# Computing the second mixer's long filter in the first stage and passing it through DRAM

**Profile.** How to read it: one execution, slowest core, us unless ns; L and a number is a source line. 1 busy time by engine, 2 the same in 40 slices (tenths; PEclk the granted TensorE clock), 3 DMA queues, 4 the chain that set the end, 5 groups by cost and what they waited for, 6 DMA issues and landing times. The chain is left out here.

```text
span 2328.8 us, 30049 instructions
## 1 busy us (share of the span) xinstructions
PE 2079.4 (89%) x11530; PEld 1665.7 (72%) x11530; DVE 1251.4 (54%) x1909; ACT 921.4 (40%) x1463; POOL 31.9 (1%) x50
## 2 busy tenths in 40 slices
PE   6899789899999999757999877899999889999995
PEld 2344357688888857527999764899999767777774
DVE  2235264555355334445775314566547577788875
ACT  2111057333133220304554113744433367677764
POOL 0300000000000000000000000000000000000000
PEclk8999899999999999878999888999999889999997
DMA  9882030223223274103554240045535388999995
GB/s 383 222 267 87 36 127 1 91 91 123 86 91 111 79 315 141 51 18 109 187 201 174 90 167 19 3 164 183 214 124 181 112 320 330 342 334 344 344 345 200
DMA packets 62295, 396.27 MB, mean 170 GB/s; under 512 B 7088, under 2 KB 15408, under 8 KB 20464
## 3 DMA queue, kind: packets, MB, share of 16 engines
q1 hardware_dynamic: 56336, 382.52, 45.5%
q0 software_dynamic: 3776, 10.24, 1.8%
q10 hardware_dynamic: 2080, 2.10, 0.3%
HBM read 377.66 MB, written 17.17 MB: 170 GB/s over the span
## 5 line engine op out<-in xcount | busy, mean ns | idle before, releaser
L1947 DVE TENSOR_TENSOR own_w_low<-ring,own_w_high 128x1024 fp32r<-128x1024 f32 (+1 forms) x240 | 308.1, 1327 | 86.1 <-ACT own_w_high L1895 85.8
L1895 ACT ACTIVATE own_w_high<-ring 128x1024 fp32r<-128x1024 f32 (+1 forms) x240 | 262.8, 1141 | 113.9 <-DMA ring<-in_up 55.7
L2361 PE MATMUL bank<-h_act,ring 128*128 128x256 f32 (+1 forms) x784 | 250.2, 478 | 12.2 <-PEq L2228 4.9
L2361 PEld LDWEIGHTS bank<-h_act,ring 128*128 128x128 f32 x784 | 154.1, 199 | 109.1 <-issue 93.3
L878 PE MATMUL bank<-h_high_ffn,w_high_ffn 128*128 128x256 f32 x704 | 201.4, 286 | 8.2 <-DVE h_low_ffn L438 4.1
L879 PE MATMUL bank<-h_low_ffn,w_high_ffn 128*128 128x256 f32 x704 | 201.1, 286 | 0.0
L880 PE MATMUL bank<-h_high_ffn,w_low_ffn 128*128 128x256 f32 x704 | 201.0, 285 | 0.0
L871 DVE TENSOR_TENSOR w_low_ffn<-ring,w_high_ffn 128x1024 fp32r<-128x1024 f32 (+1 forms) x120 | 159.0, 1327 | 74.2 <-ACT w_high_ffn L868 74.2
L868 ACT ACTIVATE w_high_ffn<-ring 128x1024 fp32r<-128x1024 f32 (+1 forms) x120 | 137.0, 1145 | 139.7 <-PE bank L880 139.7
L572 DVE RECIPROCAL scr<-scr 128x512 f32<-128x512 f32 (+2 forms) x31 | 81.7, 2635 | 170.0 <-ACT scr L550 170.0
L1809 PE MATMUL bank<-own_w_high,own_x_high 128*128 128x512 f32 (+1 forms) x384 | 149.6, 390 | 14.5 <-DVE own_w_low L1947 13.8
(11 more groups left out here) (356 smaller groups left out, 4239.6 us busy)
## 6 DMA issues: line engine op xcount, KB each, us to landing
ring<-in_up SPq DMA_DIRECT2D x132, 1024.0 KB, 5.1
ring<-in_down SPq DMA_DIRECT2D x48, 1408.0 KB, 7.0
work<-in_ada SPq DMA_DIRECT2D x26, 1024.0 KB, 15.0
ada_more<-in_ada SPq DMA_DIRECT2D x22, 1024.0 KB, 13.2
ring<-in_in_e SPq DMA_DIRECT2D x12, 1024.0 KB, 11.5
ring<-in_in_c SPq DMA_DIRECT2D x12, 1024.0 KB, 4.9
ring<-in_up0a SPq DMA_DIRECT2D x11, 1024.0 KB, 4.9
ring<-in_up0b SPq DMA_DIRECT2D x11, 1024.0 KB, 5.0
```

Of the source, the lines that this page charges most:

```text
L1895: act.activation(s.w_high[:, c % BUFFERS, a * w:(a + 1) * w], m.slot(c)[:, a * w:(a + 1) * w], ACT.Copy)\
L1947: dve.tensor_tensor(s.w_low[:, c % BUFFERS, a * w:(a + 1) * w], m.slot(c)[:, a * w:(a + 1) * w], s.w_high[:, c % BUFFERS, a * w:(a + 1) * ...
L2361: last = pe.matmul(bank[:, 0:tokens], w[:, j * P:(j + 1) * P], m.h[:, j, 0:tokens], start=(j == 0), stop=(j == KT - 1))
```

**Timings so far.**

| what | value |
| --- | --- |
| time, median of 3 runs | 2333.66 us |
| the profiled execution, its own time | 2330.61 us |
| span of the profiled execution | 2328.8 us |
| PE busy | 2079.4 us, 89% |
| DVE busy | 1251.4 us, 54% |
| ACT busy | 921.4 us, 40% |
| moved by DMA | 396.27 MB, mean 170 GB/s |

**Task.**

```python
def hyena_filter(length, w1, b1, w2, b2, w3, b3, w4, freq):
    t = jnp.linspace(0.0, 1.0, length, dtype=F32)[:, None]
...
    z = jnp.concatenate([t, jnp.cos(f * w), -jnp.sin(f * w)], axis=-1)
    fr = freq.astype(F32)
    hdn = jnp.sin(fr * (z @ w1.astype(F32) + b1.astype(F32)))
    hdn = jnp.sin(fr * (hdn @ w2.astype(F32) + b2.astype(F32)))
    hdn = jnp.sin(fr * (hdn @ w3.astype(F32) + b3.astype(F32)))
    hdn = hdn @ w4.astype(F32)
...
    decay = jnp.exp(-t * jnp.abs(deltas))
    h_fwd = hdn[:, :HY_WIDTH] * decay
    h_bwd = hdn[:, HY_WIDTH:] * decay
    k_two = jnp.concatenate([h_fwd, jnp.zeros((1, HY_WIDTH), F32), h_bwd[:0:-1]], axis=0)
    return k_two / jnp.sum(jnp.abs(k_two), axis=0, keepdims=True)

def hyena(u, conv_w, conv_b, w1, b1, w2, b2, w3, b3, w4, freq, skip):
...
    kf = jnp.fft.rfft(hyena_filter(length, w1, b1, w2, b2, w3, b3, w4, freq), n=2 * length, axis=0)
    zf = jnp.fft.rfft(z, n=2 * length, axis=1)
    y = jnp.fft.irfft(zf * kf, n=2 * length, axis=1)[:, :length]
    return (x0.astype(F32) * (y + skip.astype(F32) * z)).astype(u.dtype)

def odd_mixer(h_l, h_c, w_in, w_out, ...):
...
    yc_l = sweep_query_blocks(lambda qb: gqa_attend(qb, k_all, v_all), q_l)
    yd_l = hyena(hy_l, conv_w, conv_b, w1, b1, w2, b2, w3, b3, w4, freq, skip)
    y_l = jnp.concatenate([merge_heads(yc_l), yd_l], axis=-1) @ w_out
...
    for layer in range(DEPTH):
        mod_l = (jax.nn.silu(c) @ w_ada[layer] + b_ada[layer])[:, None, :]
        mod_c = jax.nn.silu(c_ctx) @ w_ada[layer] + b_ada[layer]
...
        h_l = modulate(x_l, sh1_l, sc1_l)
        h_c = modulate(x_c, sh1_c, sc1_c)
```

**Patch.** The three sine layers, the filter's terms, their norm and the spectrum are worked out in the first stage, in steps that stand between its modulation blocks. Their inputs (`w4`, the decay and the forward transform, 1.5 MB) come in one load of their own ahead of the modulation's weights, and the constants are loaded before the tokens. The finished spectrum (1 MB) is stored to DRAM, and the first stage ends after that store has landed, since the SBUF it lies in is the bias buffer, which the next stage fills. The odd mixer's attention loads the spectrum, the block `hyena_filter` is gone, and the ring carries one chunk less.

```diff
-    ("in_o", 10, 2048), ("hyena", 2, 2048), ("out_o", 4, 2048), ("up1", FT, 2048), ("down1", KT, SLOT),
+    ("in_o", 10, 2048), ("hyena", 1, 2048), ("out_o", 4, 2048), ("up1", FT, 2048), ("down1", KT, SLOT),
+        self.filter_rows = nc.dram_tensor("filter_rows", (P, 4 * 512), F32, kind="Internal")
...
+class Filter:
+
+
+    def __init__(self, m):
+        pair = lambda ap: ap.rearrange("p (t c) -> p t c", t=2)
+        self.given = m.bias[:, 0:3 * D]
+        self.w4, self.decay, self.dft = m.bias[0:64, 0:D], pair(m.bias[:, D:2 * D]), m.bias[:, 2 * D:3 * D]
+        self.arg, self.turns, self.red, self.act_out = (m.vals[0:64, 1664 + i * TOK:1664 + (i + 1) * TOK] for i in range(4))
+        self.fwd, self.bwd, self.even, self.odd = (pair(m.scr[:, 2048 + i * D:2048 + (i + 1) * D]) for i in range(4))
+        self.size = [m.bias[:, 3072:3584], m.bias[:, 3584:4096], m.vals[:, 3200:3712], m.vals[:, 1664:2176]]
+        self.rnorm = m.vals[:, 2688:3200]
+        self.filt = m.bias[:, 0:2 * D].rearrange("p (i c) -> p i c", i=4)
+        self.layers = [(m.p("hw1", rows=33), m.c("zT", rows=33)), (m.p("hw2", rows=64), self.act_out),
+                       (m.p("hw3", rows=64), self.act_out)]
+
+
 def first_stage(m, gain, shift):
 
 
@@ -2225,13 +2245,15 @@
     sq = m.scr[:, 0:2 * TT].rearrange("p (b t) -> p b t", b=2)
     root, rstd = m.scr[:, 2 * TT:3 * TT], m.scr[:, 3 * TT:4 * TT]
     fold_bank, norm_bank = m.bank[4], m.bank[5]
+    f = Filter(m)
     with nc.Block(no_gpsimd_drain=True) as block:
 
         @block.sync
         def _(sp):
             sp.dma_start(m.par[:, :], m.dram["par"]).then_inc(m.par_landed.sem, 16)
+            sp.dma_start(m.con[:, :], m.dram["con"]).then_inc(m.con_landed.sem, 16)
             sp.dma_start(m.x[:, :, :].rearrange("p k t -> p (k t)"), m.dram["x"]).then_inc(m.x_landed.sem, 16)
-            sp.dma_start(m.con[:, :], m.dram["con"]).then_inc(m.con_landed.sem, 16)
+            sp.dma_start(f.given, m.dram["filter"]).then_inc(m.filter_input.sem, 16)
             for b in range(ADA_FIRST):
                 load_ada(m, sp, b)
             sp.dma_start(early, m.dram["early"]).then_inc(m.early_landed.sem, 16)
@@ -2239,6 +2261,9 @@
                 m.load_chunk(sp, g)
             for b in range(2, ADA_FIRST):
                 refill_ada(m, sp, b)
+            sp.wait_ge(*m.hyena_dve.at(7))
+            sp.dma_start(m.filter_rows.ap(), f.filt.rearrange("p i c -> p (i c)")).then_inc(m.filter_stored.sem, 16)
+            sp.wait_ge(*m.filter_stored.at(16))
 
         @block.gpsimd
         def _(pool):
@@ -2259,6 +2284,9 @@
             act.wait_ge(*m.silu_cleared.at(1))
             act.activation(m.silu[:, :, 0:2], m.p("c").rearrange("p (k s) -> p k s", k=KT), ACT.Silu)\
                .then_inc(m.silu_c.sem, 1)
+            for i in range(3):
+                act.wait_ge(*m.hyena_dve.at(i + 1))
+                act.activation(f.act_out, f.red, ACT.Sin).then_inc(m.hyena_act.sem, 1)
             act.wait_ge(*m.x_landed.at(16))
             for k in range(KT):
                 if k >= 2:
@@ -2267,8 +2295,15 @@
             act.wait_ge(*m.con_landed.at(16))
             act.wait_ge(*m.norm_sum.at(KT))
             act.activation(root, norm_bank[:, :], ACT.Sqrt, bias=m.c("eps"), scale=1.0 / D).then_inc(m.norm_root.sem, 1)
-            for b in range(ADA_FIRST):
-                ada_copy(m, act, b, m.bank[b])
+            act.wait_ge(*m.hyena_dve.at(4))
+            act.activation(f.size[0], f.fwd[:, 0, :], ACT.Abs)
+            act.activation(f.size[1], f.bwd[:, 0, :], ACT.Abs)
+            ada_copy(m, act, 0, m.bank[0])
+            act.wait_ge(*m.hyena_dve.at(5))
+            act.activation(f.size[2], f.fwd[:, 1, :], ACT.Abs)
+            act.activation(f.size[3], f.bwd[:, 1, :], ACT.Abs).then_inc(m.hyena_act.sem, 1)
+            for b in range(1, ADA_FIRST):
+                ada_copy(m, act, b, m.bank[b % 2])
             act.wait_ge(*m.mod_ready.at(ADA_FIRST))
             for k in range(KT):
                 act.wait_ge(*m.norm_scaled.at(k + 1))
@@ -2279,19 +2314,56 @@
 
         @block.tensor
         def _(pe):
+            def terms(t):
+
+                for half, bank in ((0, m.bank[2]), (1, m.bank[3])):
+                    last = pe.matmul(bank[:, :], f.act_out[:, t * P:(t + 1) * P], f.w4[:, half * 512:(half + 1) * 512],
+                                     start=True, stop=True)
+                last.then_inc(m.hyena_pe.sem, 1)
+
+            def spectrum(part, of):
+
+                for i, bank in ((0, m.bank[2]), (1, m.bank[3])):
+                    for t in range(2):
+                        at = part * 512 + t * TOK + i * P
+                        last = pe.matmul(bank[:, :], f.dft[:, at:at + P], of[:, t, :], start=(t == 0), stop=(t == 1))
+                last.then_inc(m.hyena_pe.sem, 1)
+
             pe.wait_ge(*m.con_landed.at(16))
+            pe.wait_ge(*m.par_landed.at(16))
+            for i, (w, x) in enumerate(f.layers):
+                if i:
+                    pe.wait_ge(*m.hyena_act.at(i))
+                pe.matmul(m.bank[3][0:64, 0:TOK], w, x, start=True, stop=True).then_inc(m.hyena_pe.sem, 1)
             for k in range(KT):
                 pe.wait_ge(*m.norm_square.at(k + 1))
                 pe.matmul(norm_bank[:, :], m.c("ones"), sq[:, k % 2, :],
                           start=(k == 0), stop=(k == KT - 1)).then_inc(m.norm_sum.sem, 1)
             pe.wait_ge(*m.setup_dve.at(1))
             pe.matmul(m.bank[6][:, 0:2], m.c("ones", rows=64), lam, start=True, stop=True)
+            pe.wait_ge(*m.hyena_act.at(3))
+            pe.wait_ge(*m.filter_input.at(16))
+            terms(0)
             pe.wait_ge(*m.silu_c.at(1))
-            for b in range(ADA_FIRST):
-                ada_rows(m, pe, b, m.bank[b])
-                if b >= 1:
-                    ada_fold(m, pe, b - 1, fold_bank)
-            ada_fold(m, pe, ADA_FIRST - 1, fold_bank)
+            ada_rows(m, pe, 0, m.bank[0])
+            pe.wait_ge(*m.hyena_dve.at(4))
+            terms(1)
+            ada_rows(m, pe, 1, m.bank[1])
+            ada_fold(m, pe, 0, fold_bank)
+            pe.wait_ge(*m.hyena_act.at(4))
+            pe.wait_ge(*m.norm_root.at(1))
+            for i in range(4):
+                last = pe.matmul(norm_bank[:, :], m.c("ones"), f.size[i], start=(i == 0), stop=(i == 3))
+            last.then_inc(m.hyena_pe.sem, 1)
+            pe.wait_ge(*m.hyena_dve.at(5))
+            spectrum(0, f.even)
+            ada_rows(m, pe, 2, m.bank[0])
+            ada_fold(m, pe, 1, fold_bank)
+            pe.wait_ge(*m.hyena_dve.at(6))
+            spectrum(1, f.odd)
+            ada_rows(m, pe, 3, m.bank[1])
+            ada_fold(m, pe, 2, fold_bank)
+            ada_fold(m, pe, 3, fold_bank)
             pe.wait_ge(*m.early_landed.at(16))
             pe.matmul(m.bank[7][0:8, :], m.p("relb", rows=32), early[0:32, 0:512], start=True, stop=True)\
               .then_inc(m.setup_pe.sem, 2)
@@ -2304,12 +2376,42 @@
             for name, s in (("na_q", 0.125), ("da_q", 0.125), ("gqa_q", 0.125), ("nsa_q", 0.125),
                             ("mla_q", MLA_QK ** -0.5), ("subln", 1.0 - LAM_INIT)):
                 m.vstep.step(dve, dve.tensor_scalar(m.p(name), m.p(name), s, None, ALU.mult))
+            step = lambda ins: m.vstep.step(dve, ins)
+            for i in range(3):
+                dve.wait_ge(*m.hyena_pe.at(i + 1))
+                step(dve.tensor_scalar(f.arg, m.bank[3][0:64, 0:TOK], m.p("hb", i, 1, rows=64),
+                                       m.p("hfreq", rows=64), ALU.add, ALU.mult))
+                step(dve.tensor_scalar(f.turns, f.arg, 1.0 / (2 * math.pi), ROUND, ALU.mult, ALU.add))
+                step(dve.tensor_scalar(f.turns, f.turns, -ROUND, None, ALU.add))
+                for part in (TWO_PI_HI, TWO_PI_LO):
+                    step(dve.scalar_tensor_tensor(out=f.arg, in0=f.turns, scalar=-part, in1=f.arg,
+                                                  op0=ALU.mult, op1=ALU.add))
+                dve.tensor_scalar(f.red, f.arg, 3.1415925, -3.1415925, ALU.min, ALU.max).then_inc(m.hyena_dve.sem, 1)
+
+            def terms(t):
+                dve.wait_ge(*m.hyena_pe.at(4 + t))
+                step(dve.tensor_tensor(f.fwd[:, t, :], m.bank[2][:, :], f.decay[:, t, :], ALU.mult))
+                return dve.scalar_tensor_tensor(out=f.bwd[:, t, :], in0=m.bank[3][:, :], scalar=m.c("row0", t, 1),
+                                                in1=f.decay[:, t, :], op0=ALU.mult, op1=ALU.mult)
+
+            terms(0).then_inc(m.hyena_dve.sem, 1)
             dve.wait_ge(*m.norm_root.at(1))
             m.vstep.step(dve, dve.reciprocal(rstd, root))
             for k in range(KT):
                 dve.tensor_tensor(m.h[:, k, :], m.x[:, k, :], rstd, ALU.mult).then_inc(m.norm_scaled.sem, 1)
-            for b in range(ADA_FIRST):
-                ada_add(m, dve, b, fold_bank)
+            step(terms(1))
+            dve.tensor_tensor(f.even, f.fwd, f.bwd, ALU.add)
```

(38 more changed lines are left out.)

**Estimate beforehand.** Around the filter it took a chain between PE, DVE and ACT as the bound, in the first stage saturated DMA. 2333.7 - 42.3 (block removed) + 25 (longer first stage) - 3 (even mixer) = 2313.4, about 2314 us, range 2306 to 2322.

**Effect.** Change in run time: -0.47%.

The changed kernel takes 2323.77 us (median of 8 runs, 2318.42 to 2328.71). The kernel before takes 2335.53 us over its 8 runs beside it (2332.42 to 2336.78). The ratio is 0.9953, with a 95% interval of 0.994 to 0.9967: a gain of 0.5%, or 8 to 14 us. The profiled execution has a span of 2322.0 us and took 2323.8 us.

What follows compares the result with a forecast made beforehand.

Steps and rivals of the forecast that it cites:

- The removal: Odd mixer, attention's end to convolution's start: with the filter's block gone they stand about 0.6 us apart, saving 42.3 us.
- The spectrum's load: Odd mixer: loading the finished spectrum hides under the attention.
- The first stage: Kernel's start: the filter's work runs as a chain there, so the next product starts 25 us later.
- the front of the chain: First stage: constants land at 8.3 us, sine layers take 12.1 us, squares start near 21 instead of 13.5.
- The tail: First stage: difference to last tile takes 17.5 us, ending at 64; last modulation addition at 66, 23 us later.
- The wait for the store: First stage's end: store issued near 65 lands near 74, 2 us after the stage's other work.
- What comes back: Even mixer: about 3 us return, as its loads stand behind less of a queue.
- The sum: Whole kernel: 2333.7 - 42.3 + 25 - 3 = 2313.4, about 2314 us.
- The rival that transfers set the first stage: First stage costs what its transfers cost: next product near 78 us, whole near 2324 even without filter operations; no chance given.

Runs made afterwards that it cites:

- the transfers alone: The changed kernel with the 1.5 MB load, new order, 1 MB store and its wait, but none of the filter's operations: 2317.45 us.

**Why the gain was real, but only half of the one forecast.**

**The main cause.** The kernel is about 12 us faster (2335.53 to 2323.77) because the filter's block left the odd mixer, and only 12 because its chain of engine work, put into the first stage, still costs 18.5 us there. That step is the sure one, as the two kernels with and without the engine work were timed beside each other. The medians of four kernels give all the steps. With the block removed and nothing added the kernel took 2302.93 us, 32.6 less than before. With the filter's 1.5 MB load and the new order of the first loads added it took 2304.8, 1.9 more. With all of the filter's operations, but no store, it took 2323.3, 18.5 more. With the store and its wait it is the changed kernel, 2323.77, 0.5 more. The block itself was 42.6 us of pure chain, so the same work costs less than half in its new place. My reading is that it lies there beside loads that keep the DMA engines busy at a share of 1.01 until 46.2 us: with the load alone, the last modulation product of the stage still waited for its weights until 42.3 us. What the chain adds is paid in the whole, since the first stage's end is on the path to everything behind it.

**The removal: right where it was made, worth less in the whole.** I said that the block, from the attention's last operation to the convolution's first, is 42.3 us. In the changed kernel the two stand 0.39 us apart instead of 42.95, so 42.6 us are gone. But with the block removed and nothing added the whole fell by only 32.6 us, or 36.0 against the kernel before as it ran beside that run (2338.91). The spectrum's load, issued in the attention, is never waited for.

**The first stage: the right chain, sized too small, and the largest miss in the traces.** I said that its end moves by 25 us: sine layers first, squares delayed by them, then the terms, the norm and the spectrum in series with two modulation blocks. The steps fell where I put them until the filter's difference on DVE (46.5 forecast, 46.2 measured); only the start was off, as 2.1 MB at 419 GB/s are 5.0 us and not the 5.2 that I took, and the constants landed at 8.0 us, 5.5 earlier than before. With the sine layers left out the first product came 7.1 us earlier and the whole was 2318.1 instead of 2323.8 us, so that the front of the chain passes through to the first product in full. The tail was too short: I took 17.5 us from the difference to the last tile, the time of the old block, and it took 18.8 (46.2 to 65.0), and a modulation block (1.92 us of product, 1.05 of fold) now stands between its two halves; behind it the last addition took 3.1 us instead of 2. That addition moved by 25.5 us, not 23. The wait for the store then held the next product for 3.2 us more than a stage's end without a store does (3.8 us behind the engines' work instead of 0.6), where I had allowed 2. Together the next product moved by 28.6 us, not 25. By its parts: 5.8 us with the load and the new order alone, of which 2.5 are a granted clock of 0.50 instead of 0.96 over the last modulation block; 18.7 more with the engine work; 4.2 more with the store, of which 3.2 are its wait.

**What comes back: a third of what I said.** I said that about 3 us return in the even mixer, as its loads stand behind less of a queue. At the end of the odd mixer's attention the delay was still 27.6 us, so 1.1 had returned. With the wait for the store moved to GpSimd the first product came 2.2 us earlier, but 250 us into the kernel nothing of that was left (252.3 against 252.0), the convolution came no earlier (1006.9 against 1005.8), and the whole took 2323.3 us against 2323.8. So a late start is given back in part, but moving the wait saved nothing. With the transfers alone, where the engines stood idle for 25 us, the even mixer gave back 10. I take it that how much comes back depends on how far the loads run ahead in the delay; I had no row for that, and no run tests it by itself.

**What was not in my sum.** The product with the transform behind the attention took 8.76 us instead of 7.13, and the copy behind it lost 1.8 us of the lead. The windows of the kernel before and of the changed kernel from that product's start:

```profile
1027.10:1030.60 3.50, 3.49 (x8) 1.63 (x9) 0.00 (x0) 0.00 (x0) 0.00 (x0) 1.00 0.00 0
```

```profile
1012.20:1016.50 4.30, 4.23 (x6) 1.90 (x7) 0.02 (x1) 0.00 (x0) 0.00 (x0) 0.61 0.00 0
```

The granted clock is 1.00 from the start of the product before; after, its mean is 0.61 over the first 4.3 us, most of them at the lower level (1.2 GHz). In five of the six experiments the way from the convolution's start to that copy was as long as after (15.2 to 15.7 us); with the removal alone it was 13.2 us, nearly as before (13.5). The code between the attention and this product is the same in all seven of these kernels, so it doesn't fix the clock. The Trainium skill says in "TensorE: Matmul & The Clock Gate", Part 1, that the point at which the clock rises differs between runs of one kernel. The traces here show that point moving between kernels that are alike in this stretch; none of them shows two executions of one kernel.

**The sum.** By the traces, up to the copy behind the product with the transform, it is -42.6 + 27.6 + 1.8 = -13.2 us, and the medians of the whole say -11.8 (8 to 14). I forecast -42.3 + 25 - 3 = -20.3. Of the 7.1 us between, 5.6 are the delay that arrives at the attention's end (27.6 instead of 22) and 1.8 the slower product, less 0.3 for the block. The kernel before also came out at 2335.53 us over 8 runs, 1.9 above the 2333.66 of the 3 runs that I started from. With both, the forecast of 2313.4 becomes 2322.4, and 1.4 us of the measured 2323.8 stay unplaced. So in the traces the step that failed is the cost of the first stage: 25 less 3 forecast, 27.6 measured, with the slower product as a term that I had left out. The medians place the miss elsewhere: there the removal is worth 32.6 us and not 42.3, and all that was added costs 20.8 us, near the 22 that I allowed. The two accounts differ by what code that I did not change took in single executions, and which of them holds in most executions isn't shown.

**The rival that transfers set the first stage: mostly wrong, but not empty.** With the 1.5 MB load and the new order alone the first product was 5.8 us late and the whole 2304.8 us, against 2302.9 with the block removed and nothing added; the load costs some 2 us in the whole, which is within the scatter of the two. By the medians the store costs nothing in the whole beside the engine work (2323.3 without, 2323.8 with), but 12.7 us without it (2304.8 to 2317.5). Neither pair was timed side by side: by the ratios to the kernel before as it ran beside each (0.9903 without, 0.9953 with) the store would cost 0.5%. The traces say that it costs something: 250 us into the kernel the one without the store was 4.2 us ahead of the changed kernel, and it lost that lead later, in stretches where its granted clock was lower (0.81 against 1.00 in one of them). By the engines' own end the kernel without the store was 1.0 us ahead already, so some 3 us of the 4.2 are the store's. Whether they reach the whole is open.

**What stays open.** By the medians, the removal alone gave 33 to 36 us, not 42.6. In its trace 8.3 us were lost between the start and the attention's end, in code that is the same as before: 1.7 before the first product and 6.6 behind it. Of the 6.6 us, 5.6 fall in two stretches in which TensorE's granted clock was lower than before (0.80 against 0.85 from 231 to 292 us, 0.82 against 1.00 from 895 to 914 us). Why the clock was lower there, and whether it is so in most executions, no run shows. The kernel without the store had both losses too (2.4 and 3.5 us), the changed kernel neither of this size (0.4 and 0). It also stays open what the expert stage adds: it took longer than in the one trace of the kernel before in six of the seven other traces. All seven carry one chunk less in the weight ring, which puts the later chunks in other slots; no run changes that alone.

**What to carry to other kernels.**

A serial chain that moves to a stage whose end is on the path saves only what it finds idle there. Write it into the new stage's order step by step, one row for each step and every in-order wait between, and add the work of others that now stands between its steps. Then look at what the stage's end waits for: a store whose landing closes a block costs its place in the DMA queue, which depends on what is issued next to it, and what a later start gets back behind it has to be measured (1.1 us here of 28.6). And when the same instructions take longer in a second trace, read the granted clock of that stretch before looking for a cause in the code: here it made differences of 2 to 4 us in a stretch, of the size that the experiments were to tell apart.

**What the runs showed of the hardware.**

A 1 MB store from SBUF to DRAM landed within 10.4 us of SyncE's waiting in the changed kernel and within 31.7 us in the run with the transfers alone. It was issued 0.85 us behind 2 MB of modulation weights each time, but with the loads' queue still full in the second (DMA share 1.00 from 45.5 to 50.7 us) and drained in the first (0.56 from 57.0 to 66.5 us). GpSimd's 2 MB store was issued 5.2 us behind it in both. The Trainium skill says in "DMA: Bandwidth & Descriptors", section "Queues, rings and completion order", that each DMA engine takes turns between the queues for which it has work, a packet at a time. The traces agree in that the store, issued first, was still under way long after GpSimd's, of another queue, had been issued; how much of the 31.7 us is this turn-taking and how much the fuller queue ahead of it was not tested.

The same TensorE instructions took 15.96 us at a granted clock of 1.00 (before, from 889.35 us) and 19.13 and 19.48 us at 0.82 and 0.81 (with the removal alone, from 894.55 us, and without the store, from 914.50 us). Between them the code of that stretch did not change.
